# Weight pieces two blocks wide, and a new place for the expert work in every step

### What does this kernel compute?

```python
proj = rms_norm(h, attn_norm[l]) @ w_in[l]              # 1024 x 3592
...
h = h + mixed @ w_out[l]                                # 1024 x 1024
x = rms_norm(h, ffn_norm[l])
q = (x @ w_q).reshape(t, PEER_HEADS, 2, PEER_DKEY // 2) # 1024 x 2048
scores = jnp.einsum('thpd,hpnd->thpn', q, sub_keys)
s_top, i_top = lax.top_k(scores, PEER_TOPK)
...
best, pos = lax.top_k(cand, PEER_TOPK)
gates = jax.nn.softmax(best, axis=-1)
hid = jax.nn.gelu(jnp.einsum('td,thkd->thk', x_blk, u_tab[idx_blk]), approximate=False)
h = h + jnp.einsum('thk,thkd->td', g_blk * hid, v_tab[idx_blk])
```

### What does the change do?

A weight piece holds two blocks of columns side by side and a quarter of the depth, where it held one block and half of the depth; a piece has the same bytes, and a row of it is twice as long. The product goes through the pieces once: for each depth of 128 it writes two banks of every tile that shares the weights, so four banks for two tiles, and then gives the piece back. The evictions of a group come behind the expert work of both its blocks. The letters of the expert work stand in a list of their own for each of the steps, and some dots now follow the copy N within the selection (the places r0 to r21) instead of at the next step's start.

```diff
--- before.py
+++ after.py
@@ -69,13 +69,25 @@
     return BACK.get(t, ())
 
 
+WIDE = 2
+PIECES = 4
+
+
+def blocks_of(g):
+    return range(WIDE * g, WIDE * g + WIDE)
+
+
+def banks_of(kind, g, who):
+    return [f"{kind}{b}.{k}" for k in who for b in blocks_of(g)]
+
+
 def order_of_banks(t):
 
     front, out = front_of(t), []
     out += [f"nT{i}.{k}" for k in front for i in range(2)]
-    out += [f"pj{b}.{k}" for b in range(4) for k in front]
+    out += banks_of("pj", 0, front) + banks_of("pj", 1, front)
     out += [f"xT{i}.{t}" for i in range(3)]
-    out += [f"pj{b}.{k}" for b in range(4, 8) for k in front]
+    out += banks_of("pj", 2, front) + banks_of("pj", 3, front)
     out += [f"{n}.{t}" for n in
             ["sT0", "sT1", "gcum", "grow"]
             + ["cN0", "cN1", "cN2", "qhT", "khT", "kbT", "kk", "qk", "qgT", "X0"]
@@ -83,12 +95,12 @@
             + ["wT", "vn", "oo", "sn", "lg00", "lg01", "yT", "lg10", "lg11"]
             + [n for h in range(2) for n in (f"aT{h}", f"lg{h+2}0", f"lg{h+2}1", f"pv{h}")] + ["aT2", "pv2", "aT3", "pv3", "zT"]]
     tails = TAILS[t]
-    out += [f"op{i}.{k}" for i in range(2) for k in tails]
+    out += banks_of("op", 0, tails)
     out += [f"mT{i}.{k}" for k in tails for i in range(2)]
-    out += [f"wq{i}.{k}" for i in range(4) for k in tails]
+    out += banks_of("wq", 0, tails) + banks_of("wq", 1, tails)
     out += [f"{n}{i}.{k}" for k in tails for n in ("qT", "sc") for i in range(4)]
     out += [f"nT{i}.{k}" for k in back_of(t) for i in range(2)]
-    out += [f"pj{b}.{k}" for b in range(8) for k in back_of(t)]
+    out += [n for g in range(4) for n in banks_of("pj", g, back_of(t))]
     return out
 
 
@@ -96,18 +108,18 @@
 
     out = []
     if front_of(t):
-        out += [("pj", b, front_of(t)) for b in range(8)]
+        out += [("pj", g, front_of(t)) for g in range(4)]
     if TAILS[t]:
-        out += [("op", b, TAILS[t]) for b in range(2)] + [("wq", b, TAILS[t]) for b in range(4)]
+        out += [("op", 0, TAILS[t])] + [("wq", g, TAILS[t]) for g in range(2)]
     if back_of(t):
-        out += [("pj", b, back_of(t)) for b in range(8)]
+        out += [("pj", g, back_of(t)) for g in range(4)]
     return out
 
 
 BANKS = 4
-WEIGHTS = [(t, kind, b, who) for t in range(PAIRS) for kind, b, who in weights_of(t)]
-FIRST_ITEM = {(kind, b, k): 2 * i for i, (t, kind, b, who) in enumerate(WEIGHTS) for k in who}
-PRODUCT = {f"{kind}{b}.{who[-1]}": 2 * i + 2 for i, (t, kind, b, who) in enumerate(WEIGHTS)}
+WEIGHTS = [(t, kind, g, who) for t in range(PAIRS) for kind, g, who in weights_of(t)]
+FIRST_ITEM = {(kind, g, k): PIECES * i for i, (t, kind, g, who) in enumerate(WEIGHTS) for k in who}
+PRODUCT = {banks_of(kind, g, who)[-1]: PIECES * i + PIECES for i, (t, kind, g, who) in enumerate(WEIGHTS)}
 ALL_BANKS = [n for t in range(PAIRS) for n in order_of_banks(t)]
 BANK = {n: (i % BANKS, i // BANKS + 1) for i, n in enumerate(ALL_BANKS)}
 FULL = {}
@@ -125,20 +137,17 @@
     return TIMES.get(name, 1) * k + i
 
 
-SELECT = "sc:G r0:V r1:V r2:CV r3:V r5:V r9:V r11:V r13:V r15:V r17:V r20:V r21:V turn:N "
-LEAD = ("n0:R n1:UUUUUUUU pj0:UUUUUUU pj1:UUUUUUUV pj2:UUUUUUU pj3:UUUUUUUV xT:U pj4:UUUU pj5:UUUUV pj6:UUUUV pj7:UUUUUUUUU conv:V "
-        "cN:UV kbT:UV X0:V L1:UUUV L2:UV L3:UV L4:UGV L5:U L6:UUS wT:C vn:UUUUUV sn:V y:V at1:UUUUUV at2:UUUUUV at3:UUUUU pv3:UUUUU op0:UUUUUUUUR op1:UUUUUV nm:U "
-        "wq0:UUUUUU wq1:UUUUUV wq2:UUUUU wq3:UUUUV " + SELECT)
...
+SELECT = ""
 PLAN = {
-    0: "turn:N",
...
-    2: LEAD, 3: FOLLOW, 4: LEAD, 5: FOLLOW, 6: LEAD, 7: FOLLOW,
...
+    0: 'wq0:N',
...
+    2: 'n0:UUVUVU n1:UUUUUUU pj0:UUUU pj1:UUUVU pj2:UUUU pj3:UUUUUV xT:UUUUUUU pj4:UU pj5:UUUUUUU pj6:UUUUV pj7:UVUU conv:UU cN:V kbT:VU X0:RVVUUU L2:VU L3:UUU L4:U L5:UVGVUUU L6:S wT:CUUVUU vn:UUUUUUU sn:VUUUU y:VUU at1:UU at2:V at3:UU pv3:UUUUU op0:UUUUU op1:UUUUUU nm:UUUU wq0:UUUU wq1:UVUU wq2:UU wq3:UUUUU sc:UUUUU r0:GU r1:U r3:VV r4:C r5:VVV r6:V r8:V r10:NU r11:UR r12:UUVU r13:UUVV r15:UUUVU r16:V r17:RUU r18:V r19:U r20:UU turn:UU',
...
 }
 
 
@@ -285,7 +294,7 @@
 
         def wslot(i, n):
             s = (i % WSLOTS) * 2048
-            return wring[:, s:s + 4 * n].rearrange("p (k n) -> p k n", k=4)
+            return wring[:, s:s + KC // PIECES * n].rearrange("p (k n) -> p k n", k=KC // PIECES)
 
         def steps(step):
 
@@ -359,9 +368,9 @@
                 for l in range(DEPTH):
                     sp.dma_start(keys_scr[l], keys_out[:, 2048 * l:2048 * l + 2048]).then_inc(pro_scr, 16)
 
-            for i in range(2 * len(WEIGHTS)):
-                t, kind, b, who = WEIGHTS[i // 2]
-                half = i % 2
+            for i in range(PIECES * len(WEIGHTS)):
+                t, kind, g, who = WEIGHTS[i // PIECES]
+                k0 = KC // PIECES * (i % PIECES)
                 if i == 16:
                     sp.dma_start(v3(keys_in, 32, P), peer_keys.rearrange("l h p n d -> n (l h p) d")).then_inc(pro_key, 16)
                     sp.dma_start(h3[:, 1:TILES], x3[:, 1:TILES]).then_inc(pro_rest, 16)
@@ -369,8 +378,8 @@
                     tables()
                 if i >= WSLOTS:
                     sp.wait_ge(w_used, i - WSLOTS + 1)
-                src, n = {"pj": (w_in_d, BLK), "op": (w_out_d, 512), "wq": (wq_d, 512)}[kind]
-                sp.dma_start(wslot(i, n), src[layer(who[0]):layer(who[0]) + 1, :, 4 * half:4 * half + 4, n * b:n * b + n].rearrange("o p k n -> p (o k) n")
+                src, n = {"pj": (w_in_d, WIDE * BLK), "op": (w_out_d, WIDE * 512), "wq": (wq_d, WIDE * 512)}[kind]
+                sp.dma_start(wslot(i, n), src[layer(who[0]):layer(who[0]) + 1, :, k0:k0 + KC // PIECES, n * g:n * g + n].rearrange("o p k n -> p (o k) n")
                              ).then_inc(wrow[i % WSLOTS], 16)
             out_d = out[0].rearrange("(t p) d -> p t d", p=P)
             sp.wait_ge(out_ready, 1)
...
@@ -806,20 +817,23 @@
                                                start=(q == 0), stop=(q == 2 * NV - 1))
                 ins.then_inc(usedV, 1)
 
-            def product(kind, b, who, left, n):
-
-                i0 = FIRST_ITEM[kind, b, who[0]]
-                for k in who:
-                    w = fill(f"{kind}{b}.{k}")
-                    for half in range(2):
-                        i = i0 + half
-                        pe.wait_ge(wrow[i % WSLOTS], 16 * (i // WSLOTS + 1))
-                        for kc in range(4 * half, 4 * half + 4):
-                            ins = nc.tensor.matmul(w[:, 0:n], left(k, kc), wslot(i, n)[:, kc % 4, :], start=(kc == 0), stop=(kc == 7))
-                        if k == who[-1]:
-                            ins.then_inc(w_used, 1)
-                    if k != who[-1]:
-                        filled(f"{kind}{b}.{k}", ins)
+            def product(kind, g, who, left, n):
+
+                names = banks_of(kind, g, who)
+                deep = KC // PIECES
+                for piece in range(PIECES):
+                    i = FIRST_ITEM[kind, g, who[0]] + piece
+                    pe.wait_ge(wrow[i % WSLOTS], 16 * (i // WSLOTS + 1))
+                    for kc in range(deep * piece, deep * piece + deep):
+                        for k in who:
+                            for b in blocks_of(g):
+                                name = f"{kind}{b}.{k}"
+                                w = fill(name) if kc == 0 else work[BANK[name][0]]
+                                ins = nc.tensor.matmul(w[:, 0:n], left(k, kc), wslot(i, WIDE * n)[:, kc % deep, n * (b % WIDE):n * (b % WIDE) + n],
+                                                       start=(kc == 0), stop=(kc == KC - 1))
+                                if kc == KC - 1 and name != names[-1]:
+                                    filled(name, ins)
+                    ins.then_inc(w_used, 1)
 
             def first_left(k, kc):
                 return (nTk if k % 2 else nT[:])[:, kc * P:(kc + 1) * P]
...
```

More of the change, by code:

```diff
@@ L125, in nth @@
     return TIMES.get(name, 1) * k + i
-SELECT = "sc:G r0:V r1:V r2:CV r3:V r5:V r9:V r11:V r13:V r15:V r17:V r20:V r21:V turn:N "
-LEAD = ("n0:R n1:UUUUUUUU pj0:UUUUUUU pj1:UUUUUUUV pj2:UUUUUUU pj3:UUUUUUUV xT:U pj4:UUUU pj5:UUUUV pj6:UUUUV pj7:UUUUUUUUU conv:V "
-        "cN:UV kbT:UV X0:V L1:UUUV L2:UV L3:UV L4:UGV L5:U L6:UUS wT:C vn:UUUUUV sn:V y:V at1:UUUUUV at2:UUUUUV at3:UUUUU pv3:UUUUU op0:UUUUUUUUR op1:UUUUUV nm:U "
-        "wq0:UUUUUU wq1:UUUUUV wq2:UUUUU wq3:UUUUV " + SELECT)
-FOLLOW = ("n0:RUUUUUUV pj0:UUUU pj1:UUUU pj2:UUUU pj3:UUUU xT:UUV pj4:UU pj5:UUV pj6:UU pj7:UUV conv:UUV cN:UUV kbT:UUV "
-          "X0:UUV L1:UUUV L2:UU L3:UUV L4:UU L5:UUV L6:UUU vn:UUUUUUU sn:UUUV y:GSC at1:UUUUVV at2:UUUUUVV at3:UUUUUVV pv3:UUUUU op0:UUUUUUUUURV op1:UUUUUU nm:UU "
-          "wq0:UUUUUUU wq1:UUUUUUU wq2:UUUUUUU wq3:UUUUUUUV " + SELECT)
-PLAN = {
-    0: "turn:N",
-    1: "n0:RUUUUUU pj0:UUUU pj1:UUUU pj2:UUUU pj3:UUUU xT:UUU pj4:UUU pj5:UUU pj6:UUU pj7:UUU conv:UUU cN:UUU kbT:UUU X0:UUU "
```

(57 more changed lines are left out.)

### Where does the old version spend its time?

One profiled execution on the slowest core, in us unless ns is written; L12 is line 12 of the kernel. 1 busy time (PEld: TensorE's weight loads), 2 busy tenths in 40 slices (PEclk: granted clock), 3 DMA queues, 4 the chain that ended last, 5 costly groups with the idle time before them and its releaser, 6 DMA issues.

```text
span 3383.5 us, 30864 instructions
## 1 busy us (share of the span) xinstructions
PE 2063.6 (61%) x9038; PEld 947.2 (28%) x9038; DVE 2241.2 (66%) x4995; ACT 824.3 (24%) x2484; POOL 2004.8 (59%) x2084
## 2 busy tenths in 40 slices
PE   7693566696663655597574456588675366632245
PEld 4541422244220322143331232134331132200001
DVE  3448965866758775776748876766677876675540
ACT  3211232222322230312313221223313222210111
POOL 1005464656647765665656766555665767577675
PEclk9796677798776878799777687789877677865556
DMA  9179789999999999999999999999999999999999
GB/s 297 64 245 370 240 332 402 392 400 407 373 402 409 404 355 402 408 396 404 375 402 408 408 378 404 405 392 402 383 402 406 401 381 380 406 409 409 410 409 368
DMA packets 395013, 1272.37 MB, mean 376 GB/s; under 512 B 37490, under 2 KB 78520, under 8 KB 393568
## 3 DMA queue, kind: packets, MB, share of 16 engines
q0 software_dynamic: 295744, 1075.38, 81.1%
q1 hardware_dynamic: 97808, 185.95, 15.2%
q10 hardware_dynamic: 1296, 9.08, 0.7%
HBM read 1264.07 MB, written 6.20 MB: 375 GB/s over the span
## 4 chain that ended last, share of the span: by engine, by line
DMA 32%; PE 21%; DVE 17%; POOL 14%; issue 12%; ACT 3%; PEldq 0%; POOLq 0%; DVEq 0%; PEld 0%; ACTq 0%
DMA ring<-in_peer_v,idxR 14%; POOL ring L436 14%; PE work L818 10%; DMA ring<-in_peer_u,idxU 10%; DVE ring L1115 9%; DMA wring<-in_w_in 4%; PE accs L805 4%; DMA wring<-in_peer_wq 4%; PE work L791 3%; PE work L782 1%; PE work L930 1%; DVE projB L1127 1%; ACT arena L471 1%; DVE projB L1123 1%; DVE arena L1293 0%
## 5 line engine op out<-in xcount | busy, mean ns | idle before, releaser
L1115 DVE CUSTOM_DVE_ANT_0 ring<-ring,n2U 128x1024 f32<-128x1024 f32 x1024 | 1215.8, 1219 | 457.2 <-DMA ring<-in_peer_u,idxU 421.0
L436 POOL DMA_INDIRECT ring<-in_peer_u,idxU x1024 | 993.1, 970 | 719.0 <-issue 263.0
L436 POOL DMA_INDIRECT ring<-in_peer_v,idxR x1024 | 995.5, 972 | 616.0 <-issue 271.9
L805 PE MATMUL accs<-ring,wv 128*32 128x512 f32 x4096 | 732.5, 851 | 749.8 <-DMA ring<-in_peer_v,idxR 726.3
L818 PE MATMUL work<-wring,nT 128*128 128x449 f32 (+1 forms) x1024 | 474.2, 621 | 61.7 <-DMA wring<-in_peer_wq 30.1
L805 PEld LDWEIGHTS accs<-ring,wv 128*32 128x32 f32 x4096 | 150.0, 136 | 1236.0 <-issue 1082.0
L818 PE MATMUL work<-wring,arena 128*128 128x512 f32 (+1 forms) x736 | 341.4, 617 | 45.2 <-DMA wring<-in_peer_wq 40.2
L499 ACT ACTIVATE wv<-stack,coefR 128x32 f32<-128x32 f32 x1024 | 237.9, 309 | 392.7 <-PE accs L805 391.9
L818 PEld LDWEIGHTS work<-wring,nT 128*128 128x128 f32 x1024 | 210.1, 210 | 317.4 <-issue 267.0
L471 ACT ACTIVATE arena<-work 128x512 f32<-128x512 f32 (+3 forms) x224 | 120.5, 562 | 496.3 <-PE work L782 269.4
L818 PEld LDWEIGHTS work<-wring,arena 128*128 128x128 f32 x736 | 149.9, 207 | 229.3 <-issue 193.3
(11 more groups left out here) (294 smaller groups left out, 2057.1 us busy)
## 6 DMA issues: line engine op xcount, KB each, us to landing
wring<-in_w_in SPq DMA_DIRECT2D x80, 898.0 KB, 15.8
wring<-in_peer_wq SPq DMA_DIRECT2D x64, 1024.0 KB, 20.1
wring<-in_w_out SPq DMA_DIRECT2D x32, 1024.0 KB, 19.9
ring<-in_peer_u,idxU POOLq DMA_INDIRECT x1024, 11.5
ring<-in_peer_v,idxR POOLq DMA_INDIRECT x1024, 12.1
arena<-keys_scr ACTq DMA_DIRECT2D x8, 1024.0 KB, 9.0
keys_scr<-ring SPq DMA_DIRECT2D x2, 1024.0 KB, 4.9
hbuf<-in_x SPq DMA_DIRECT2D x1, 1536.0 KB, 14.5
```

The lines of the kernel that those rows point to most:

```text
L436: nc.gpsimd.indirect_dma_start(ring[:, s * D:(s + 1) * D], None, table, bass.IndirectOffsetOnAxis(ap=idx, axis=0)).then_inc(row_in[s], 16)
L805: ins = nc.tensor.matmul(acc[c][quarter(r), :], wv[:, d * QUARTER:(d + 1) * QUARTER], ring[:, s * D + 512 * c:s * D + 512 * c + 512], star ...
L1115: V.tensor_tensor_reduce(out=rw, in0=rw, in1=n2U[:], scale=1.0, scalar=0.0, op0=ALU.mult, op1=ALU.add, accum_out=hid[:, kk:kk + 1]).then_i ...
```

### How long did it take before?

| | |
|---|---|
| time, median of three (lowest to highest) | 3390.07 us (3389.31 to 3390.24) |
| the profiled execution: its time, its span | 3385.61 us, 3383.5 us |
| VectorE, TensorE, GpSimd, ScalarE busy | 66%, 61%, 59%, 24% |
| moved by DMA | 1272.37 MB, mean 376 GB/s |
| weight pieces | 80 of 898 KB, 96 of 1024 KB |
| weight piece, median from issue to landing | 15.8 to 20.1 us |
| a dot of 128 x 1024 on VectorE | 1219 ns |

### What was expected?

After its first 500 us the kernel was taken as bound by the amount it moves. Gains of 17 us (weight stretches), 25 (attention) and 8 (second step's start) sum to 50 of 3390: 3340 us expected, range 3285 to 3390.

### What happened to the run time?

The edit saved 1.2% of the run time.

| | before | after |
|---|---|---|
| time, median of six (lowest to highest) | 3389.98 us (3389.31 to 3391.85) | 3351.23 us (3343.53 to 3353.60) |
| ratio to before, 95% interval | | 0.9880 (0.9867 to 0.9893) |
| the profiled execution: its time, its span | 3385.61, 3383.5 us | 3341.65, 3339.9 us |
| moved by DMA | 1272.37 MB, 395013 packets | 1272.38 MB, 349958 packets |

A forecast was written before the change was run, and what follows sets the result against it.

The forecast's parts named there:

- Full but slow DMA: Weight stretches: full DMA moves 400 instead of 410 GB/s, about 22 us over an estimated 900 us; longer rows return 17 us.
- Dips in attention: Attention part of the steps: DMA falls idle while GpSimd waits for ring slots, about 50 us; half comes back, 25 us.
- the new places mix sums and dots more evenly: Attention and selection: moved expert work shortens GpSimd's waits for row sums (333 us) and dots (261 us); 25 us back.
- The first step: Weights of the first step: largely TensorE's own time, so no gain was counted.
- the start of the second: Second step's start, 180 GB/s with VectorE busy 19 of 20 us: keeps its dots and most of its mixer; 8 us may return.
- The first step's weights are largely TensorE's own time: First step: the reason given for counting no gain from its weights.
- The strongest way to the other side: Lead steps' late evictions stall TensorE; selection dots stretch VectorE's chain: 8 us in each of seven steps, near 3400 us; slower: 0.10.

### Why was the prediction right, and where its terms were wrong?

The forecast was 3340 us, between 3285 and 3390, faster with a chance of 0.84; the time is 3351.23 us against 3389.98. Direction and range hold. Of the 50 us of gain that were forecast 39 came, and not from where they were forecast: one term was right, one far too large and one too small, and that the last two partly cancel is luck.

**The main cause is the length of the rows in a weight piece.** With the change otherwise whole, but each piece loaded with rows of one block (1796 and 2048 bytes) instead of two, the kernel took 3400.9 us, 50 us more than the change and 11 more than the kernel before. With as many transfers, but long rows, it took 3349.2 us. What long rows change is the share of the DMA: in the 20 us from 260 us on, weights and gathered rows got equally many packets before (1470 and 1469) and after (1128 each). A packet of weights is one row, so the weights had 2.55 of 7.89 MB before and 4.07 of 8.19 MB after.

The terms below are measured in windows of 20 us, as the time that each loses against the 410 GB/s of gathered rows alone. Those before 440 us are the start, the later ones are slow (the DMA is full) or idle (it is not).

**Full but slow DMA: forecast 17 us, measured 20.** The forecast read that weight stretches moved 400 GB/s at a full DMA where rows alone move 410, and let longer rows return most of that. The slow windows lose 25.9 us before and 5.9 after; every run with long rows has 6 to 7, every run with short rows 22 to 26. This is the smaller part of what long rows bring: with short rows in the changed kernel, the slow windows cost 17 us more, the start 12 and the idle windows 29. The bytes stay the same while the weight queue's packets fall from 97,808 to 52,752. A page of the Trainium skill, "DMA: Bandwidth & Descriptors", gives a packet a small fixed overhead in its section "Why small descriptors are slow (HBM only)"; the direction agrees with 409 against 400 GB/s here, but the page's example is a descriptor of 256 bytes, much shorter than 1796.

**Dips in attention: forecast 25 us, measured 4.** The step that failed is "the new places mix sums and dots more evenly" with half of the dips given back. Idle windows of the DMA cost 63.1 us before and 58.9 after, hardly more than the 3 us between the change and the same kernel with two transfers for each piece (61.7 us): the dips moved. The forecast laid the dips to the places alone. In the runs the places made them worse by 33 us while the rows were short, and better by 17 us, against old places, with long rows. GpSimd's waits for dots fell from 261 to 188 us, while those for row sums rose from 333 to 361.

**The first step: forecast nothing, and 8 us at the start of the second; measured 20 together.** "The first step's weights are largely TensorE's own time" holds up to about 260 us, where only 2.8 us were gained (128.6 us lost before, 125.8 after). It fails at the last piece of that step, which shares the DMA with the first gathered rows: it landed in 14.25 us instead of 23.57, and the first dot came 13.8 us earlier. The forecast looked at TensorE's busy time and not at what ended its last wait. Not all of the 20 us comes from there. With short rows and the new places alone the last piece still took 23.74 us, and yet the start lost 8.6 us less than before.

**The terms were added as if they were independent, and they are not.** This is the larger error of method. The old and new places are those of the expert work; narrow pieces have short rows, wide ones long rows:

| time, us | old places | new places |
|---|---|---|
| narrow pieces | 3390.0 | 3406.5 |
| wide pieces | 3371.5 | 3351.2 |

Wide pieces gain 18 us with the old places and 55 with the new ones. The new places cost 17 us with narrow pieces and gain 20 with wide ones. Idle windows show the dependence: 63.1 and 96.2 us in the upper row, 75.8 and 58.9 in the lower. With the new places and narrow pieces, at the deepest dip, a weight piece took 24.86 us to land and TensorE waited for pieces six times, a row sum behind them held the ring's slots, and GpSimd waited 40.6 us, after which the DMA fell to 232 GB/s. With the whole change, but short rows, the idle windows cost 87.9 us, and with long rows 58.9 (61.7 with as many transfers), at the same places and the same walk through the pieces. So the rows of the weights decide whether a given list of places keeps the gathers supplied. The matmuls of TensorE wait for pieces of the query weights 70 us before, 72 with the new places alone, 72 with the whole change but short rows, and 20 with the whole change. That the landing time is the link is read from that one dip and from these waits, not tried by itself.

A rule of the Trainium skill bears on the landing time. The page "DMA: Bandwidth & Descriptors" says in "Queues, rings and completion order" that each DMA engine goes round the queues that have work, one packet at a time. By that rule longer packets bring the weight queue a larger part of a shared engine. The trace agrees: equally many packets from both queues at 260 us, before and after, and half of the bytes for the weights instead of a third. The median landing of all pieces falls from 18.2 to 9.6 us with wide pieces and the old places, and to 9.3 us with the whole change.

**The strongest way to the other side** was that groups of four banks and dots inside the selection would slow each step, to 3400 us. The whole change shows no such loss: GpSimd waited for row numbers 206 us before and 200 after, nearly all of it once, in the first step, and the weight products' three longest waits for ScalarE add up to 15 us before and 16 after. The new places did end on that side, at 3406.5 us, but only with narrow pieces. There too the products waited 16 us for ScalarE, GpSimd 214 us for row numbers, 205 of them in the first step; the stretch that was read shows waits for weights. Waits for a bank alone were not singled out.

Three things stay open. Why wide pieces with the old places have 12.7 us more idle time than before was not taken apart; GpSimd's longer waits for dots (299 against 261 us) say where, not why. And in the start, how much of the 13 us by which the new places beat the old ones with wide pieces (162.5 against 175.6 us lost) is owed to which of the moved gathers, dots and sums was not tried. And no run tells what the new walk through the pieces is worth with long rows; with short rows the new places ran 5.6 us faster with it (3400.9 against 3406.5 us), which the intervals of the two runs do not clearly separate.

### What carries over to other kernels?

When two streams share a full DMA, lengthen the rows of the one that the compute waits for: here, at equal bytes and transfer sizes, rows of 3592 and 4096 bytes instead of 1796 and 2048 brought the weights from a third to half of the bytes, cut their median landing from 18.2 to 9.6 us with the places of the gathers unchanged, and raised the total rate by 2%. A schedule of background work fits the landing times that it was placed for, so try it together with the change of transfers, and do not add gains that were estimated apart. For a step's end, look for the wait that ends last, even if the engine's busy share says that it is the limit.

### What did the runs show of the hardware?

A row of a weight piece was one packet at either length: 45,056 packets fewer for 45,056 rows fewer. At a full DMA share the mix of weights and gathered rows moved 400 GB/s with short rows and 409 with long ones, and the DMA share did not show the difference, for both read 1.03. With work in both queues the DMA moved equally many packets of each, 1469 and 1470 in 20 us with short rows and 1128 of each with long ones, so the row length of a stream set its share of the bytes. Two transfers of half a piece took no longer than one: 14.36 against 14.25 us for the last piece of step 0, and 3349.2 against 3351.2 us in all.
